# Expert stages of a two-block network: the slot-weight products in the gate product's bank, and the preceding expert's scatter ahead of the folds

## What was changed

The slot-weight matmuls of expert e+1 are put into bank 4 (the gate product's, already copied out by ScalarE at that time) in place of the fold bank, and wait for that copy in place of `y_l`. Their reader, one reduction on VectorE, reads bank 4, and the gate product of e+1, which overwrites the bank, waits for that reduction; two waits on it ahead of other matmuls are dropped. The scatter of e-1 moves from behind the gate product of e+1 to between gather and folds.

```diff
             def gate(e):
                 pe.wait_ge(s.xg_lo, f0 + PER * (e // PER) + PER)
+                pe.wait_ge(s.wg_out, v0 + e + 1)
                 if e >= 1:
                     pe.wait_ge(s.gate_out, v0 + e)
...
             def slot_weights(e, bank):
-                if e >= 2:
-                    pe.wait_ge(s.y_lo, 2 * (v0 + e) - 3)
+                if e >= 1:
+                    pe.wait_ge(s.gate_out, v0 + e)
...
                 product(up_bank, e, 2, rows_of(e, 0), True, False)
-                if e == 0:
-                    pe.wait_ge(s.wg_out, v0 + 1)
                 if e + 1 < E:
-                    slot_weights(e + 1, fold_bank)
+                    slot_weights(e + 1, 4)
                 product(up_bank, e, 3, rows_of(e, 4), False, True)
                 g, j = fill_of(e)
                 if e >= 1:
@@
                 if g < E // PER:
                     pe.wait_ge(s.xg_lo, f0 + PER * g + j)
                     gather(g, j, 7)
-                if e + 1 < E:
-                    pe.wait_ge(s.wg_out, v + 2)
+                if e >= 1:
+                    scatter(e - 1)
                 pe.wait_ge(s.gate_out, v + 1)
...
                 m.then_inc(s.folded, 1)
                 if e + 1 < E:
                     gate(e + 1)
-                if e >= 1:
-                    scatter(e - 1)
                 pe.wait_ge(s.h_lo, v + 1)
                 product(up_bank, e, 4, hidden, True, True)
```

## The program it belongs to

```python
def moe(h, router_w, router_b, w_gate, w_up, w_down):   # 16 experts, top 2 of one group of four
    x = h.reshape(-1, D)                                # 256 x 1024
    ...                                                 # w: weight of each token for each expert, 0 if not chosen
    y = jnp.zeros_like(x)
    for e in range(N_EXPERTS):                          # w_gate, w_up 1024 x 512, w_down 512 x 1024
        he = (jax.nn.silu(x @ w_gate[e]) * (x @ w_up[e])) @ w_down[e]
        y = y + w[:, e:e + 1] * he
    return y.reshape(B, S, D)
```

## The kernel as it stood

| | |
|---|---|
| median of 3 runs | 1875.55 us (1875.23 to 1877.11) |
| the profiled execution | 1875.06 us, span 1873.2 us |
| TensorE, VectorE, ScalarE busy, whole span | 83%, 64%, 50% |
| in 980 to 1230 us (experts of the second layer): TensorE, VectorE, ScalarE busy of 250 us | 229.81, 226.28, 203.68 us |
| DMA there | 97% of the time, 358 GB/s |
| granted TensorE clock there | 0.99 |
| time from one expert's `silu` product (L1092) to the next, second layer | 17.25 us with a gather, 17.15 us without; 19.97 us from 1013.93 to 1033.90 and from 1085.69 to 1105.65 |
| idle TensorE before L909, until `y_l` L1061, in 56 waits | 33.2 us of matmul, 45.2 us of weight load |
| VectorE in the last expert of the second layer | `y_l` pair 1236.91 to 1238.32, silu product 1240.92, low part of hT 1241.83 |

### Profiler output for the unedited kernel

One profiled execution on the slowest core, in us unless ns is written; L12 is line 12 of the kernel. 1 busy time (PEld: TensorE's weight loads), 2 busy tenths in 40 slices (PEclk: granted clock), 3 DMA queues, 4 the chain that ended last, 5 costly groups with the idle time before them and its releaser, 6 DMA issues. The chain is left out here.

```text
span 1873.2 us, 19483 instructions
## 1 busy us (share of the span) xinstructions
PE 1547.1 (83%) x7522; PEld 1277.4 (68%) x7522; DVE 1199.7 (64%) x1633; ACT 938.9 (50%) x1127; POOL 0.2 (0%) x4
## 2 busy tenths in 40 slices
PE   5998858999985958999668999964779889689976
PEld 4886646777774756887567777743558777589965
DVE  3734657899986553455569899865547454457752
ACT  3444326788874342333358878753334433345542
POOL 0000000000000000000000000000000000000000
PEclk9999888999997977555879999986889999889988
DMA  7553234999995360000329999972225425435530
GB/s 273 185 184 130 90 112 168 352 362 347 364 366 204 107 217 23 1 1 1 112 98 361 342 356 362 362 276 77 90 73 195 147 68 168 135 123 165 176 125 34
DMA packets 127106, 343.35 MB, mean 183 GB/s; under 512 B 8780, under 2 KB 15388, under 8 KB 110492
## 3 DMA queue, kind: packets, MB, share of 16 engines
q1 hardware_dynamic: 117456, 327.37, 49.6%
q10 hardware_dynamic: 9548, 14.62, 2.4%
HBM read 340.92 MB, written 1.05 MB: 183 GB/s over the span
## 5 line engine op out<-in xcount | busy, mean ns | idle before, releaser
L428 DVE TENSOR_TENSOR wlo<-raw,whi 128x2048 fp32r<-128x2048 f32 x314 | 702.0, 2267 | 215.6 <-ACT whi L422 214.3
L422 ACT ACTIVATE whi<-raw 128x2048 fp32r<-128x2048 f32 x314 | 583.3, 1894 | 83.3 <-PE PS L471 39.2
L471 PE MATMUL PS<-whi,th 128*128 128x512 f32 (+1 forms) x608 | 243.3, 400 | 13.6 <-DVEq L376 13.6
L471 PE MATMUL PS<-wlo,th 128*128 128x512 f32 (+1 forms) x608 | 241.9, 398 | 0.0
L471 PE MATMUL PS<-whi,tl 128*128 128x512 f32 (+1 forms) x608 | 241.4, 397 | 0.0
L887 PE MATMUL PS<-whi,xg 128*128 128x512 f32 x512 | 210.0, 410 | 0.0
L887 PE MATMUL PS<-wlo,xg 128*128 128x512 f32 x512 | 205.4, 401 | 0.0
L471 PEld LDWEIGHTS PS<-whi,th 128*128 128x128 f32 x608 | 117.3, 193 | 43.5 <-DVEq L376 16.5
L471 PEld LDWEIGHTS PS<-whi,tl 128*128 128x128 f32 x608 | 117.1, 193 | 27.5
L471 PEld LDWEIGHTS PS<-wlo,th 128*128 128x128 f32 x608 | 117.4, 193 | 26.8
L887 PEld LDWEIGHTS PS<-wlo,xg 128*128 128x128 f32 x512 | 98.0, 191 | 21.2
(11 more groups left out here) (356 smaller groups left out, 2373.7 us busy)
## 6 DMA issues: line engine op xcount, KB each, us to landing
raw<-in_moe_w_gate SPq DMA_DIRECT2D x64, 1024.0 KB, 6.9
raw<-in_moe_w_up SPq DMA_DIRECT2D x64, 1024.0 KB, 8.0
raw<-in_moe_w_down SPq DMA_DIRECT2D x64, 1024.0 KB, 7.3
raw<-in_w_in SPq DMA_DIRECT2D x32, 1024.0 KB, 5.2
raw<-in_ret_w_in SPq DMA_DIRECT2D x24, 1024.0 KB, 5.2
raw<-in_w_up SPq DMA_DIRECT2D x20, 1024.0 KB, 5.2
raw<-in_w_down SPq DMA_DIRECT2D x10, 1024.0 KB, 5.1
raw<-in_ret_w_out SPq DMA_DIRECT2D x8, 1024.0 KB, 5.0
```

The lines of the kernel that those rows point to most:

```text
L422: nc.scalar.activation(s.whi[:, high, 0:kc, 0:wide], s.raw[:, slot, 0:kc, 0:wide], ACT.Copy).then_inc(s.hi_done, 1)
L428: nc.vector.tensor_tensor(s.wlo[:, slot, 0:kc, 0:wide], s.raw[:, slot, 0:kc, 0:wide], s.whi[:, high, 0:kc, 0:wide], ALU.subtract).then_inc ...
L471: last = nc.tensor.matmul(PS[:, 2 * p + tt, 0:wide], x[:, c0 + c, tt * P:(tt + 1) * P], w[:, k, c, 0:wide], start=(kb == 0 and c == 0 and ...
```

## Forecast, written ahead of the run

A ring through three engines, not one engine, was taken to bound the expert stages. The terms +6.4, -4.5, -1.5 and +3.7 sum to about +4 us: 1879.5 us, range 1873.0 to 1884.5.

## On the chip

Slower: a run takes 0.83% more time than it did.

The changed kernel takes 1892.66 us (median of 4, 1889.71 to 1895.18) against 1876.33 us before (median of 4, 1875.23 to 1880.23): ratio 1.0083, 95% interval 1.0062 to 1.0104, or 15.6 us more by the ratio. The profiled executions have spans of 1887.9 and 1873.2 us.

The account below looks back on a forecast made before the run.

Parts of the forecast that it names:

- The ring in the steady experts: Each of 16 experts with a gather: y_l to the folds' end takes 6.0 us against 5.65, 0.4 us more, +6.4.
- The selections: Four experts behind a selection: TensorE's wait shrinks to about 1.25 us and the clock holds, -1.1 us each, -4.5.
- The experts without a gather: Ten experts without a gather lose a wait for the up copy; DMA at 97% leaves perhaps 0.15 us each, -1.5.
- The last expert: In each last expert the scatter, which used to fill the wait for hT, delays the folds: +1.86 us each, +3.7.
- The forecast's strongest case for a faster kernel: Splits tolerate later folds, gather experts cost nothing, slow clock goes, experts without gather gain 0.4 us: about 1869 us; chance 0.10.

## Afterwards

### Why the direction was right and the size wrong

The forecast was slower by 4 us, 1879.5 us, with a range up to 1884.5. The measured time is 1892.66 us, 15.6 us above the kernel before by the ratio of 1.0083.

**Main cause.** The change has two halves that act in opposite directions. The slot weights in bank 4 alone, with the scatter where it was and with the new wait at the entry of the stage, make the kernel 28 us faster (1847.4 us, ratio 0.9852). The scatter ahead of the folds alone makes it 52 us slower (1928.0 us, 1.0279); on top of the slot weights it costs 43 us (0.9852 to 1.0083). Both act on the ring through three engines that sets the period of an expert: end of folds, ScalarE's silu and weight split, VectorE's splits, the pair of y_l, then gather and folds on TensorE; in the changed kernel a second path, through the low part of hT (the expert's hidden values) and TensorE's down products, is as long up to the gather. Before the change the slot weights and the second half of the up product stood on it behind y_l, with 33.2 us of waits ahead of the slot weights; these waits are gone. The scatter's 1.86 us, which stood in a gap where TensorE otherwise waits for the low hT, are now on the ring. Moved alone, it made the plain periods with a gather 1.84 us longer (17.24 to 19.09 on average), those without a gather only 1.0, and of the selections' periods the first 1.9 and the second 3.3, there with a slow clock. With slot weights and scatter both moved a plain period is 17.68 us; with the scatter put back it is about 15.9, where VectorE is busy 99% and TensorE 98% of the time. What is left of the two halves is a small loss, and 9.9 us of the 15.6 go with the wait at the entry: with that wait alone taken away the kernel took 1880.29 us, ratio 1.0030.

**The ring in the steady experts: right.** The forecast was 0.4 us more for an expert with a gather, from 6.0 against 5.65 us between y_l and the end of the folds. It measured 0.43 (17.25 to 17.68), 6.6 us in all against 6.4 forecast; the part behind y_l is 6.07 us. TensorE waited 1.17 us for the low hT, where 1.3 were forecast, and reached the gather 13.06 us after the folds, as forecast.

**The selections: right.** In the two experts of a layer behind which VectorE also makes a new selection of tokens, it was forecast that the wait gets shorter and the clock holds, -1.1 us each. TensorE's wait for y_l there went from 2.19 us (ahead of the slot weights) to 1.18 us (ahead of the gather). Their periods went from 19.98 to 18.88 us, -4.3 us in all.

**The experts without a gather: mis-sized.** The forecast held DMA, busy 97% of the time, to be nearly the limit, and allowed 0.15 us each, ten times. It measured 0.35 us in eight periods, -2.8 us instead of -1.5. The premise was wrong: with the scatter put back DMA moved 389 GB/s in the same stage, against 358 before. A busy share of 97% at 358 GB/s was not a limit. The Trainium skill, Perfetto Trace Analysis, section Roofline, says that 358 GB/s is a core's share when both cores of a pair read, and that one core alone can pull about 120% of it. The trace agrees: 389 GB/s are 109%.

**The last expert: right, but not all of it.** The scatter that filled the wait for hT now delays the folds: 1.91 and 1.88 us in the two layers, where 1.86 were forecast. Not forecast was that the down products behind the wait of 1.90 us would run at the lower clock, at steps of 0.43 instead of 0.23 us, 1.5 us more in each layer (8.51 instead of 6.97 us from the last silu product to the last y_l), 3.1 in all. It is no fixed cost: with the entry's wait taken away the same wait was 1.91 us, and the down products kept the full clock.

**The step that failed: the entry.** The forecast summed the periods of the experts and had no term for the entry of the stage, expert 0, so it put it at nothing. The diff adds a wait for the slot weights' reduction to every gate product. For expert 0 it guards nothing, since its slot weights lie in bank 6 and the gate product writes bank 4; but VectorE makes that reduction only behind a weight split of 2.28 us and the gather's low part. TensorE stood idle 2.78 us, and then the granted clock was 0.67 over the gate product and the first half of the up product, which together took 8.07 us instead of 5.68. That is 2.9 + 2.4 = 5.3 us in the first layer, and 10.8 us were measured in the two. Added to the forecast of 4 it would have given about 15. The remaining two misses, +3.1 us in the tails and 1.3 us more gained in the experts without a gather, partly cancel. Put into the kernel before, by itself, this wait cost 8.8 us (ratio 1.0047): the entry was 11.2 us longer, and 1.5 us came back in each layer, where the clock now held at the first selection. So the wait costs this without the rest of the change, and taking it out of the changed kernel gave 9.9 us back; that includes the 3.1 us of the tails, where the clock then held. Without the wait the changed kernel was 0.30% (5.6 us) above the kernel before, close to the 4 us of the forecast.

**The rival that the page suggests: refuted as the cause of the miss.** The largest new row of the page is the idle time for the low hT, 39.1 us. Taking the entry's wait away gave 9.9 us with those 39.1 us all in place. Nor are they, on balance, a loss against the kernel before, since they stand in place of its 33.2 us of waits for y_l ahead of the slot weights. But they are not slack either: with the scatter put back behind the gate product the row is 2.7 us and the kernel 43 us faster, so most of what the moved scatter costs appears in it. In a steady expert the path through the low hT and the down products reaches the gather no earlier than the path through y_l ends (1134.64 and 1134.59 us).

**The forecast's strongest case for a faster kernel: right in two points.** It had the experts with a gather cost nothing, since splits tolerate later folds. They don't: the periods grew by 0.43 us, and VectorE still waits 1.31 us for ScalarE's weight split behind the silu product. The slow clock behind the selections did go, as the forecast itself had it, and 0.35 of its 0.4 us for the experts without a gather came about.

### What to carry to other kernels

Where a ring through several engines sets the period, work on an engine that is often idle is free only in the gap that is off the ring; moved to the ring it costs up to its full time (1.84 of 1.86 us in the experts with a gather here, 1.0 in those without), and the page then shows the old gap as a new wait. Such a new wait is not the cause, and it isn't slack either: ask what left the gap. Judge each half of a change by itself: one half here was worth 28 us and was hidden by the other. A wait that is moved into a helper also acts on the first and the last call, so walk through entry and last turn as well as the steady turn, and look at what the other engine does ahead of the awaited instruction in its own order.

### What the hardware showed unexpectedly

The granted clock after an idle time is not fixed by its length. Behind a wait of 2.19 us at the first selection the matmuls ran at steps of 0.43 us (the lower of the levels of 1.2 and 2.4 GHz) in the kernel before, and at 0.23 us in the kernel before with only the wait at the entry added; there, behind 2.20 us at the second selection, they were at 0.43 again. Behind 1.90 and 1.91 us ahead of the last down products the slow level came in one kernel and not in the other. So the price of a wait is its length, plus a slow stretch that may or may not come: 2.4 us behind 2.78, 1.5 us behind 1.90. What decides between the two isn't shown. The Trainium skill, TensorE: Matmul & The Clock Gate, section "What's actually happening", says that the number of slow matmuls at a kernel's start differs from run to run of the same kernel. The traces here show such a difference behind equally long waits in different kernels, and within one.
